# A decoder layer on one core: sample attention placed next to prompt attention, the gated unit behind it, residual products behind the scores, square roots tile by tile

**Profile.** How to read it: one execution, slowest core, us unless ns; L and a number is a source line. 1 busy time by engine, 2 the same in 40 slices (tenths; PEclk the granted TensorE clock), 3 DMA queues, 4 the chain that set the end, 5 groups by cost and what they waited for, 6 DMA issues and landing times.

```text
span 1286.7 us, 12851 instructions
## 1 busy us (share of the span) xinstructions
PE 1089.2 (85%) x4406; PEld 599.3 (47%) x4406; DVE 659.0 (51%) x1685; ACT 446.6 (35%) x1249; POOL 380.8 (30%) x382
## 2 busy tenths in 40 slices
PE   5999999796898997989999987778777877877876
PEld 4777877564567765644544432222322222322211
DVE  2362212555311212555676766666666766667554
ACT  3232210333202202144453544444544434444343
POOL 0410011550000000224544545434443444434440
PEclk9999996898998998989999999999899999999989
DMA  8420131742264852489999999999999999999994
GB/s 309 132 99 34 34 120 61 292 144 79 75 236 176 351 209 95 166 327 416 406 428 425 419 426 427 427 427 426 426 427 426 427 426 427 426 427 427 426 427 204
DMA packets 59906, 387.99 MB, mean 302 GB/s; under 512 B 8320, under 2 KB 11328, under 8 KB 15168
## 3 DMA queue, kind: packets, MB, share of 16 engines
q0 software_dynamic: 43520, 306.24, 57.2%
q1 hardware_dynamic: 14016, 78.83, 16.4%
q10 hardware_dynamic: 2304, 2.10, 0.5%
HBM read 381.19 MB, written 5.42 MB: 300 GB/s over the span
## 4 chain that ended last, share of the span: by engine, by line
PE 52%; DMA 29%; ACT 9%; DVE 6%; issue 2%; POOL 2%; ACTq 0%; SPq 0%; POOLq 0%; DVEq 0%
DMA near<-peer_uv,idx 20%; PE ps L1111 16%; PE ps L611 14%; DMA far<-peer_uv,idx 8%; PE ps L619 8%; PE ps L719 1%; ACT L1394 1%; ACT dg L1414 1%; ACT L1405 1%; DVE near L1958 1%; PE ps L1093 1%; ACT wv L1409 1%; PE ps L990 1%; PE ps L615 1%; PE ps L1031 1%
## 5 line engine op out<-in xcount | busy, mean ns | idle before, releaser
L1111 PE MATMUL ps<-near,dg 128*128 128x512 f32 (+1 forms) x852 | 416.2, 619 | 79.4 <-ACT dg L1414 79.3
L2048 POOL DMA_INDIRECT near<-peer_uv,idx x213 | 233.0, 1094 | 400.8 <-PE ps L1111 283.1
L1958 DVE CUSTOM_DVE_ANT_0 near<-near,XN 128x1024 f32<-128x1024 f32 x192 | 235.3, 1225 | 150.4 <-DMA near<-peer_uv,idx 150.4
L1111 PEld LDWEIGHTS ps<-near,dg 128*128 128x128 f32 (+1 forms) x852 | 148.9, 186 | 309.7 <-ACT dg L1414 176.8
L1111 PE MATMUL ps<-far,dg 128*128 128x512 f32 (+1 forms) x300 | 149.7, 629 | 44.1 <-ACT dg L1414 44.1
L611 PE MATMUL ps<-xT,W 128*128 128x288 f32 x672 | 180.3, 412 | 1.3 <-DVE xT L1457 0.9
L1405 ACT ACTIVATE gl<-act 128x1 f32<-128x1 f32 x288 | 58.0, 201 | 336.0 <-DVE act L1958 335.8
L611 PEld LDWEIGHTS ps<-xT,W 128*128 128x128 f32 x672 | 128.1, 193 | 62.7 <-issue 34.0
L1414 ACT ACTIVATE dg<-const,wv 128x128 f32<-128x128 f32 (+1 forms) x288 | 113.0, 392 | 10.5 <-PE ps L1111 1.1
L1111 PEld LDWEIGHTS ps<-far,dg 128*128 128x128 f32 (+1 forms) x300 | 49.5, 182 | 143.8 <-ACT dg L1414 98.1
L2048 POOL DMA_INDIRECT far<-peer_uv,idx x75 | 78.6, 1048 | 109.1 <-PE ps L1111 100.4
(11 more groups left out here) (393 smaller groups left out, 1137.2 us busy)
## 6 DMA issues: line engine op xcount, KB each, us to landing
W<-w_in SPq DMA_DIRECT2D x11, 1024.0 KB, 4.9
MR<-mk_s SPq DMA_DIRECT2D x8, 1024.0 KB, 13.9
MR<-mv_s SPq DMA_DIRECT2D x8, 1024.0 KB, 10.6
W<-peer_wq SPq DMA_DIRECT2D x8, 1024.0 KB, 5.0
W<-ca_wk SPq DMA_DIRECT2D x4, 1024.0 KB, 5.2
W<-ca_wv SPq DMA_DIRECT2D x4, 1024.0 KB, 5.4
W<-w_out SPq DMA_DIRECT2D x4, 1024.0 KB, 6.1
W<-ca_wq SPq DMA_DIRECT2D x4, 1024.0 KB, 4.8
```

The costliest lines, as they stand in the source:

```text
L1111: ins = mm(PS[0:m, 2 + 2 * t + half, :], dg[:, n % DGS, 0:m], row(n)[:, D + half * 512:D + (half + 1) * 512], start=False, stop=False, ski ...
L1958: V.tensor_tensor_reduce(out=u, in0=u, in1=x, scale=1.0, scalar=0.0, op0=ALU.mult, op1=ALU.add, accum_out=M["act"][:, par, k:k + 1]).then_ ...
L2048: G.indirect_dma_start(row(n), None, io["peer_uv"], bass.IndirectOffsetOnAxis(ap=M["idx3"][:, it % 3, k:k + 1], axis=0))\
```

**Timings so far.**

| | us |
|---|---|
| median of 3 runs | 1289.66 (1289.48 to 1291.23) |
| the profiled execution's own time | 1288.55 |
| its span in the profile | 1286.7 |
| PE busy, of the span | 1089.2 (85%) |
| DVE, ACT, POOL busy | 659.0, 446.6, 380.8 |
| mean granted clock of TensorE, share of full speed | 0.957 |

**Reference program.**

```python
h = rmsnorm(x) @ w_in                       # split among four mixers of width 256
ya = rwkv7_mixer(...)                       # chunked scan with a matrix state
yb = fox attention (prompt: causal; sample: paged cache of 256 positions, with log-forget decays)
yc = u * (tril(ws) . layernorm(v)) ,  u, v = gelu(h_c)      # the gated unit, "sgu"
yd = dilated attention (prompt and sample)
x += concat(rms-normalized ya, yb, yc, yd) @ w_out
x += cross_attend(rmsnorm(x), memory keys and values) @ ca_wo
x += peer_ffn(rmsnorm(x))                   # 8 heads: top 16 of 16384 experts by product keys
y  = rmsnorm(x)
```

**Change tried.**

- `ORDER`: `sattn` follows `attn` directly, and `sgu` follows `sattn`. Both are split by engine: DVE prepares the decays (`decays`: LFP, LFN) before `attn`; ACT and DVE do the unit's gelu and variances (`sgu_gate`), then the sample softmax (`sattn_soft`), then the unit's roots and scaling (`sgu_norm`), then the rest. All four `gnorm` groups come last, as (0, 3) and (1, 2), so the last one to be ready is group 2. PE does 12 products of filling (`gap("sa")`) before the sample transposes and 6 (`gap("sb")`) behind them; nothing is left for `fill` 19. LFP and LFN get places of their own, and `GN_BANK` other banks.
- `residual([0, 1])` moves from the end of `norm(1)` to the end of `score(1)`.
- Three heads instead of four come before `first`; rounds 0 to 4 carry block 35 + it and `score(3 + it)`.
- `norm_stat` and `norm` take each tile's root right behind its square. A root of a constant is taken at the very start, and the load of `const` is issued ahead of that of x.

```diff
...
     put("soft", 64)
+    put("LFP", 2, P)
+    put("LFN", P, rows=TS)
...
     put("OS", 2, 2 * GW)
-    put("LFP", 2, P)
-    put("LFN", P, rows=TS)
...
         [("lin", 0), ("mem_stat", None), ("lin", 1), ("lin", 2), ("mem_turn", None), ("lin", 3), ("rw_pre", None), ("rw_kk", None), ("rw_vec", None), ("rw_tile", 0), ("rw_tile", 1),
-         ("rw_scan", None), ("rw_tile", 2), ("rw_sample", None), ("rw_out", None), ("fill", 11), ("lf", None), ("attn", None),
-         ("sgu", None), ("gnorm", (0, 2)), ("sattn", None), ("gnorm", (1, 3)), ("fill", 19)]
+         ("rw_scan", None), ("rw_tile", 2), ("rw_sample", None), ("rw_out", None), ("fill", 11), ("lf", None),
+         ("decays", None), ("attn", None), ("sgu_gate", None), ("sattn_soft", None), ("sgu_norm", None), ("sattn", None),
+         ("sgu", None), ("gnorm", (0, 3)), ("gnorm", (1, 2)), ("fill", 19)]
...
         + [("scross_k", None), ("cross", None), ("scross_v", None)] + [("lin", b) for b in range(28, 32)] + [("norm", 1)]
-        + [s for h in range(4) for s in (("lin", 32 + h), ("score", h))] + [("first", None)]
+        + [s for h in range(3) for s in (("lin", 32 + h), ("score", h))] + [("first", None)]
...
     PART = hX[:].rearrange("p k n -> p (k n)")[:, 0:D]
-    GN_BANK = (6, 2, 7, 3)
+    GN_BANK = (6, 7, 5, 4)
...
     def _(sp):
+        sp.dma_start(M["const"][:, 0:CFIRST], io["const"][:, 0:CFIRST]).then_inc(S.sem("const0_in"), 16)
         sp.dma_start(M["x"][:, 0, :], io["x_all"][0:P, :]).then_inc(S.sem("x0_in"), 16)
-        sp.dma_start(M["const"][:, 0:CFIRST], io["const"][:, 0:CFIRST]).then_inc(S.sem("const0_in"), 16)
...
             load_block(b)
-        sp.wait_ge(*at("dve_gn", 3))
+        sp.wait_ge(*at("dve_gn", 2))
...
             if b == 20:
-                pe.wait_ge(*at("dve_gn", 3))
+                pe.wait_ge(*at("dve_gn", 2))
...
                 pe.wait_ge(*at("dve_sg", ("v", t)))
-                if t == 0:
-                    pe.wait_ge(*at("dve_at", ("o", NA - 1)))
...
                 if g == 0:
-                    pe.wait_ge(*at("dve_sg", ("y", 2)))
+                    pe.wait_ge(*at("dve_at", ("sc", NA - 1)))
...
                 ins.then_inc(*inc("pe_sa", ("sc", g)))
+            gap("sa", 12)
+            pe.wait_ge(*at("act_at", ("pt", NA - 1)))
...
+            gap("sb", 6)
+            pe.wait_ge(*at("dve_at", ("o", NA - 1)))
...
                 pe.wait_ge(S.sem("gv_in" if g == 0 else "dv_in"), 16 * 16 if g == 0 else 16)
-                pe.wait_ge(*at("act_gn", ("rms", 2 * g)))
...
             pe.wait_ge(*at("act_nx", (i, 2, 1)))
-            if i == 1:
-                residual([0, 1])
...
             ins.then_inc(S.sem("pe_s"), 1)
+            if h == 1:
+                residual([0, 1])
...
                 ins.then_inc(*inc("pe_v", n))
-                if it < 4:
-                    product(LAST[35 + it] + k // KC, k % KC)
-            if it < 4:
-                score(4 + it)
+                if it < 5:
+                    product(LAST[34 + it] + k // KC, k % KC)
+            if it < 5:
+                score(3 + it)
...
                   M[kind][0:m, t, :], ACT.Square, accum_out=stat[0:m, i:i + 1]).then_inc(*inc("act_sq", i))
-            for i in range(first, end):
-                m = rows_of(*NORMS0[i])
...
+        A(stat[:, 31:32], cst("eps")[:, 0:1], ACT.Sqrt)
...
-        def sgu():
+        def sgu_gate():
...
             A(hT[:, CU:CU + 2, :], hT[:, CU:CU + 2, :], ACT.Gelu).then_inc(*inc("act_sg", "u"))
-            for t, (t0, m) in enumerate(TILES):
-                catch_up(("sg", t))
-                act.wait_ge(*at("dve_sg", ("var", t)))
-                A(soft[0:m, 44 + t:45 + t], soft[0:m, 38 + t:39 + t], ACT.Sqrt, scale=1.0 / GW,
-                  bias=cst("eps", m, 1)).then_inc(*inc("act_sg", ("rms", t)))
...
-        def sattn():
...
+        def sattn_soft():
...
                     .then_inc(*inc("act_sa", ("p", g)))
+            catch_up("sa")
...
+        def sgu_norm():
+            for t, (t0, m) in enumerate(TILES):
+                act.wait_ge(*at("dve_sg", ("var", t)))
+                A(soft[0:m, 44 + t:45 + t], soft[0:m, 38 + t:39 + t], ACT.Sqrt, scale=1.0 / GW,
+                  bias=cst("eps", m, 1)).then_inc(*inc("act_sg", ("rms", t)))
...
+        def sattn():
...
                 A(PTs[0:TS, g, 2, :], PS[0:TS, 4 + g, 2 * P:3 * P], ACT.Copy).then_inc(*inc("act_sa", ("pt", g)))
+            catch_up("sb")
...
+        def sgu():
+            for t in range(3):
+                catch_up(("sg", t))
...
                 A(XN[0:m, t, :], X1[0:m, t, :], ACT.Square, accum_out=softx[0:m, t:t + 1]).then_inc(*inc("act_nq", (i, t)))
-            for t, (t0, m) in enumerate(TILES):
...
                     .then_inc(*inc("act_dg", n))
-                if it < 4 and k == KC:
-                    evacuate_units(LAST[35 + it], LAST[35 + it] + 1)
+                if it < 5 and k == KC:
+                    evacuate_units(LAST[34 + it], LAST[34 + it] + 1)
...
                         finish(it // HEADS - 1)
-            if it < 4:
-                evacuate_units(LAST[36 + it] - 1, LAST[36 + it])
-                score(4 + it)
+            if it < 5:
+                evacuate_units(LAST[35 + it] - 1, LAST[35 + it])
+                score(3 + it)
...
             "lin": evacuate, "mem_stat": lambda: norm_stat(3, 5), "fill": fill, "rw_pre": rw_pre, "rw_kk": rw_kk,
-            "rw_tile": rw_tile, "rw_scan": rw_scan, "rw_out": rw_out, "lf": log_forget, "attn": attn, "sgu": sgu,
-            "sattn": sattn, "gnorm": gnorm, "norm": norm, "cross": cross, "scross_k": scross_k,
+            "rw_tile": rw_tile, "rw_scan": rw_scan, "rw_out": rw_out, "lf": log_forget, "attn": attn,
+            "sgu_gate": sgu_gate, "sattn_soft": sattn_soft, "sgu_norm": sgu_norm, "sattn": sattn, "sgu": sgu,
+            "gnorm": gnorm, "norm": norm, "cross": cross, "scross_k": scross_k,
...
-        def sgu():
+        def sgu_gate():
...
+        def sgu_norm():
...
+            for t, (t0, m) in enumerate(TILES):
+                v = VL[0:m, t, :]
...
+        def sgu():
...
-        def sattn():
+        def decays():
...
+        def sattn_soft():
...
+        def sattn():
...
             "lin": linear_add, "rw_pre": rw_pre, "rw_kk": rw_kk, "rw_vec": rw_vec, "rw_tile": rw_tile,
-            "rw_scan": rw_scan, "rw_sample": rw_sample, "rw_out": rw_out, "lf": log_forget, "attn": attn,
-            "sgu": sgu, "sattn": sattn, "gnorm": gnorm, "norm": norm, "cross": cross, "scross_k": scross_k,
+            "rw_scan": rw_scan, "rw_sample": rw_sample, "rw_out": rw_out, "lf": log_forget, "decays": decays,
+            "attn": attn, "sgu_gate": sgu_gate, "sattn_soft": sattn_soft, "sgu_norm": sgu_norm, "sattn": sattn,
+            "sgu": sgu, "gnorm": gnorm, "norm": norm, "cross": cross, "scross_k": scross_k,
...
-        pool.wait_ge(*at("dve_gn", 3))
+        pool.wait_ge(*at("dve_gn", 2))
...
```

8 lines of the change are left out of this document (4 added, 4 removed).

**Predicted.** Bytes were taken to bound the kernel behind the first gather, PE's waits ahead of it. Gains of 29.0 us before and 4.5 behind, 33.5 off 1288.55, gave 1255.1; the median 1.1 above, 1256, range 1249.5 to 1264.

**After the run.** The kernel now needs 2.5% less time.

The changed kernel takes 1259.42 us (median of 8 runs, 1255.57 to 1261.30); the kernel before took 1291.44 beside it. The ratio is 0.9749, 95% interval 0.9731 to 0.9766: 32.0 us less. 1256.0 was forecast, with a range of 1249.5 to 1264.0. The profiled execution took 1260.43, its span is 1258.6, so 28.1 us less than the span before; 26.2 of them lie ahead of the first gather (510.31 for 536.50), where 29.0 were forecast, and 1.9 behind it, where 4.5 were.

The account below looks back on a forecast made before the run.

Parts of the forecast that it names:

- the start: Start of the kernel: table loaded before x lands and each root behind its square bring block 0's product 3.5 us sooner.
- the middle: From prompt attention to the last scaling: the new order takes 39.6 us with the decays, against 54.1, gaining 14.5.
- the start of `w_out`: First two blocks of `w_out`: x lands in time, prompt tiles take 17.5 us instead of 20.8, gaining 3.3.
- the norms: `norm(0)` and `norm(1)`: DVE scales tile 0 right behind its own add, gaining 1.5 and 2.8 us.
- the residual: Behind `norm(1)`: eight residual products move behind `score(1)`, so the first gather comes 3.4 us earlier.
- Rival (b): Middle: gelu, variances, softmax and roots get in each other's way, gain only 8 to 9 us; 1262 us, chance 0.12.
- Three heads: Behind the first gather: PE's first row 7.1 us sooner, less 2.6 for a fifth loaded round, gaining 4.5.
- no slice under 420 GB/s after round 1: Sign in the rounds: the DMA rate stays at or above 420 GB/s in every slice after round 1.
- rival (a): Rounds 2 to 4: DMA runs dry or the topk wait partly shows; 1261 to 1264 us, chance 0.14.
- Rival (c): Start and `norm(1)`: each table switch on the path is worth 1.38 us more, 2.8 together; 1253 us, chance 0.03.
- Rival (d): Head of rounds 1 to 5: DVE's wait for the score is uncovered, 9 us each; 1301 us, chance 0.03.
- Rival (e): Front of the kernel: the start's gain is lost on some later wait for a load; 1260 us, chance 0.06.

Follow-up runs that it names:

- start_back: The changed kernel with its start as before (constants loaded behind the first tile, three squares ahead of three roots, no early root): 1262.15 us, ratio 0.9766.
- fill_late: The changed kernel with about half of the middle's filling products put off behind the attention, and SP's loads of X issued earlier: 1251.04 us, ratio 0.9666.
- roots_grouped: The changed kernel with all three squares ahead of the three roots again in `norm(0)` and `norm(1)`: 1263.80 us, ratio 0.9778.
- no_head_loads: The changed kernel without the loads of the last four heads' weight blocks, so these heads' rows are chosen by wrong scores: 1256.36 us, ratio 0.9718.

**Why the prediction was right, and where not.**

At the first gather, 29.0 us were forecast and 26.2 came: the start 2.8 (3.5 forecast), the middle 8.9 (14.5), the start of `w_out` 3.3 (3.3), the norms 6.1 (4.3), a faster clock behind `norm(0)` 1.6 (no term), the residual 3.4 (3.4).

**The start** (3.5): 3.30 at the first product, 3.70 by start_back, whose whole is 4.5 with runs that overlap. Right. At the end of the prompt's attention 1.74 were to be seen, 2.8 with the 1.1 that the decays cost, as forecast (PE's wait for the first log-forget sum is 4.97 for 3.87).

**The middle** (14.5) is the step that failed: 8.9 was measured, 10.0 less the decays' 1.1, below its bounds of 11 to 16.5, and the sum 38.5 became 44.1. The scores took 5.6 (5.7 forecast), the transposes and weighted sums 8.2 (8.9), the last copy, squares, sum and root 3.1 (2.9), DVE's four groups 11.5 (11.6). What was mis-sized is the filling: the row says 2.86 us and "x12", and I read twelve products. It was six, and 31 products cost 14.5 us (5.45 + 2.76 + 2.75 + 2.86 + 0.70) instead of 7.4. The three stretches that hold them took 15.7 us for 9.4; these 6.3 less the weighted sums' 0.7 are the 5.6. fill_late shows it from the other side: 16 of the products put off, `w_out` 6.9 us sooner counted from the scores' start. Rival (b) had the size (8 to 9 of gain) and named another reason, waits between the gelu, softmax and roots; PE had no such wait. The residual's "eight products" are four by the same count, without harm, since that term goes by the whole row.

**The start of `w_out`** (3.3): 17.5 us from 333.02 to the end of the second block's prompt tiles, 17.5 forecast, and the slow clock 2.24 for 2.1.

**The norms** (1.5 and 2.8): 2.8 and 3.35 between the profiles, 2.5 and 3.4 by roots_grouped. The mechanism is right: DVE's scaling comes 1.55 and 2.9 us sooner behind its own add. What the term left out is that PE's transposes and ACT's copies behind it take 3.8 and 4.6 us for 5.0, and that behind `norm(0)` the blocks run faster, 1.6 us more; in `norm(0)` both go with the clock, which is full now.

**The residual** (3.4): right at the first gather, nothing that the runs can tell in the time. The step took the first gather for the end of the stage; the rounds begin with ACT's gate, and that waits for the third score.

**Three heads** (4.5): PE's first row came 19.5 us behind the first gather, exactly as forecast, and the kernel gained 3.0 to 4.9 us. But the shares are others. Counted from the mark, PE's first row (563.13, 529.82 after) came 65.5 us before and 51.6 now: 3.35 for the norm and 10.5, a whole head, with nothing for the residual. The forecast's 3.4 and 7.1 are the same 10.5: two wrong shares with a right sum.

**Rounds**: "no slice under 420 GB/s after round 1" was wrong, and rival (a) happened in the first profile by 2.7 us; the second has it not. Round 5's first row came 219.9 and 217.3 us behind the first gather, earlier than the "about 225" (222.4 before). That bytes alone set the pace holds from round 7 on, and no_head_loads refutes it for the rounds that carry a head's products. Rival (c) stays refuted: "ScalarE: Activation LUTs" of the Trainium skill (What ACT_TABLE_LOAD costs) counts 1.38 us of drain with each load, and in roots_grouped the load ends at 489.33 and the root starts at 489.35. Rival (d) found its waits, of 7.4 to 8.3 us, and they were all but free. Rival (e) is refuted by start_back.

In all the saving was 32.0 us where 33.7 were forecast (1256 from 1289.66); the rest of the 3.4 by which the time was missed is that the kernel before measures 1291.44 beside it. That this is so close is in part luck: 3.4 of norms and clock that the forecast didn't have made up for most of the middle's 5.6.

**What to carry to other kernels.**

Before a group's time is divided by its count, make sure what one count is: two instructions of a float32 product are two counts, and a price read from such a row is half the true one. Work that fills an engine's waits is free only where the engine would stand: put it beside the longest chain of another engine and only there. Here that also kept the clock at full behind the chain (7.17 us for 9.41). And price an edit at the event that lets the next stage begin, not at the first sign of that stage: an earlier first transfer is worth nothing if the first use waits for something else.
